# Decoder layer on eight cores: fewer weight casts at the start, and one load of each key and value weight in the first slot

**Profiler page.** How to read it: one execution, slowest core, us unless ns; L and a number is a source line. 1 busy time by engine, 2 the same in 40 slices (tenths; PEclk the granted TensorE clock), 3 DMA queues, 4 the chain that set the end, 5 groups by cost and what they waited for, 6 DMA issues and landing times.

```text
span 3163.1 us, 52166 instructions; the slowest of 8 cores (3132.9 to 3163.1 us)
## 1 busy us (share of the span) xinstructions
PE 2521.8 (80%) x14152; PEld 1044.1 (33%) x14152; DVE 1449.7 (46%) x2264; ACT 1825.5 (58%) x1966; POOL 440.9 (14%) x464
## 2 busy tenths in 40 slices
PE   2346647878887899789987799888998998899867
PEld 1112223333333333233333333333333333333333
DVE  3254344455447443654426534445435344433435
ACT  1023325656655676557764677666775767777631
POOL 1010010011101111111102201102111111111112
PEclk9668778989998999989998999999999999999979
DMA  9945567557545453443545345443545344434423
GB/s 182 191 128 137 104 130 158 145 122 182 150 124 154 123 153 103 147 140 98 155 115 151 99 113 145 144 108 99 152 112 166 98 109 126 130 97 116 117 78 118
DMA packets 465627, 412.67 MB, mean 130 GB/s; under 512 B 259728, under 2 KB 343312, under 8 KB 463312
## 3 DMA queue, kind: packets, MB, share of 16 engines
q1 hardware_dynamic: 453040, 386.40, 44.3%
q0 software_dynamic: 12320, 22.94, 5.7%
HBM read 364.49 MB, written 85.46 MB: 142 GB/s over the span
## 4 chain that ended last, share of the span: by engine, by line
PE 59%; DVE 11%; DMA 10%; issue 9%; ACT 6%; SPq 2%; POOL 2%; DVEq 0%; ACTq 0%; POOLq 0%
PE ps L726 31%; PE ps L801 16%; PE ps L776 7%; ACT sb_pt L960 6%; DMA hres<-sb_row 2%; DMA wbf_cb<-w_cb 1%; PE ps L823 1%; DMA sb_esc<-sumd 1%; DMA ktd_own<-sb_kst 1%; DVE sb_stt L1005 1%; DVE sb_row L1128 1%; DVE sb_er L1078 1%; PE ps L833 1%; DVE sb_stt L1007 1%; PE ps L814 1%
## 5 line engine op out<-in xcount | busy, mean ns | idle before, releaser
L960 ACT ACTIVATE sb_pt<-ps,sb_bmr 128x1024 bf16<-128x1024 f32 (+3 forms) x1596 | 1611.1, 1060 | 1040.6 <-PE ps L776 843.3
L801 PE MATMUL ps<-sb_pt,sb_vbuf 128*128 128x512 bf16 (+3 forms) x3192 | 818.4, 380 | 126.2 <-DVE sb_er L1078 45.9
L726 PE MATMUL ps<-sb_xTt,sb_wr 128*128 128x512 bf16 (+1 forms) x2624 | 691.2, 392 | 47.4 <-DVE sb_rm L1222 11.4
L801 PEld LDWEIGHTS ps<-sb_pt,sb_vbuf 128*128 128x128 bf16 x3192 | 301.7, 100 | 493.7 <-issue 207.1
L1189 DVE COPY sb_tg<-ps 128x512 f32<-128x512 f32 x288 | 198.6, 690 | 508.1 <-PE ps L726 507.8
L776 PE MATMUL ps<-sb_QX,sb_kbuf 32*128 32x512 bf16 (+3 forms) x1610 | 310.6, 380 | 112.5 <-ACT sb_pt L960 64.5
L726 PEld LDWEIGHTS ps<-sb_xTt,sb_wr 128*128 128x128 bf16 x2624 | 236.4, 100 | 370.7 <-issue 156.6
L776 PE MATMUL ps<-sb_QT,sb_kbuf 32*128 32x512 bf16 (+3 forms) x1582 | 304.8, 380 | 60.6 <-ACT sb_pt L960 56.8
L726 PE MATMUL ps<-sb_xT,sb_wr 128*128 128x512 bf16 x992 | 278.8, 411 | 26.2 <-DVE sb_xT L1152 12.3
L1285 DVE SCALAR_TENSOR_TENSOR sb_mg<-sb_tg,ps 128x512 f32<-128x512 f32 x192 | 131.7, 686 | 139.4 <-PE ps L726 133.0
L996 ACT ACTIVATE sb_tg<-sb_tg,sb_bg 128x512 f32<-128x512 f32 x192 | 138.0, 720 | 83.8 <-DVE sb_tg L1189 83.6
(11 more groups left out here) (114 smaller groups left out, 2205.9 us busy)
## 6 DMA issues: line engine op xcount, KB each, us to landing
sb_wr<-wbf_cb SPq DMA_DIRECT2D x456, 256.0 KB, 3.6
sb_wbr<-wbf_br SPq DMA_DIRECT2D x64, 384.0 KB, 3.6
sb_row<-x_own SPq DMA_DIRECT2D x32, 512.0 KB, 5.0
sb_row<-x_oth SPq DMA_DIRECT2D x32, 512.0 KB, 4.9
sb_wv<-wbf_v SPq DMA_DIRECT2D x16, 1024.0 KB, 7.9
hres<-sb_row SPq DMA_DIRECT2D x32, 512.0 KB, 4.0
sb_er<-recd SPq DMA_DIRECT2D x64, 256.0 KB, 4.7
sb_row<-hres SPq DMA_DIRECT2D x32, 512.0 KB, 4.3
```

Of the source, the lines that this page charges most:

```text
L726: ins = e.matmul(out, lhsT=l, rhs=r, start=(n == 0), stop=(n == len(pairs) - 1))
L801: ins = e.matmul(ps[:, (4 + c) * 512 + lo:(5 + c) * 512], lhsT=vb[:, tile_of(s, half), c0:c0 + 128], rhs=pt[:, half, c * 512 + lo:(c + 1) ...
L960: e.activation(out=pt[:, half, :].rearrange("p (c q) -> p c q", c=2)[:, :, lo:CH], in_=ps[:, 2 * half * 512:(2 * half + 2) * 512].rearrang ...
```

**Starting point.**

| | us |
|---|---|
| median of the timed runs | 3171.49 |
| fastest and slowest of them | 3165.22, 3341.2 |
| the profiled execution's own time | 3164.71 |
| span of its slowest core | 3163.1 |
| PE busy in the span | 2521.8 (80%) |
| ACT busy | 1825.5 (58%) |
| DVE busy | 1449.7 (46%) |
| POOL busy | 440.9 (14%) |

**Reference program.**

```python
def reference(x, mem, ...):
    h = layer_norm(x, ln_in_g, ln_in_b)
    return hybrid_layer(h, mem, 0, w_in[0], ...)

def hybrid_layer(x, mem, ...):
    proj = jnp.einsum('bsd,de->bse', x, w_in)
    pool_u, pool_z, dq_, dk_, dv_, diff_z, mq_, mem_z, gates = parts
    pooled = causal_multiscale_pool(u)      # windows 2, 4, 8, 16
    pooled = jnp.einsum('bsgc,gce->bsge', pooled, pool_w).reshape(b, s, BRANCH_WIDTH) * pool_scale
    o_pool = pooled * jax.nn.silu(pool_z)
    att = differential_attention(q, k, v, lam)   # causal, distance penalty, two softmax maps
    att = rms_norm(att, diff_norm_g) * (1.0 - lam_init)
    o_diff = att.reshape(b, s, BRANCH_WIDTH) * jax.nn.silu(diff_z)
    mkv = jnp.einsum('bmd,de->bme', mem, w_mem_kv)
    o_mem = memory_cross_attention(mq, mk, mv).reshape(b, s, BRANCH_WIDTH) * jax.nn.silu(mem_z)
    o = jnp.stack([o_pool, o_diff, o_mem], axis=2)
    y = jnp.einsum('bsnc,ncd->bsnd', o, w_branch)
    g = jax.nn.sigmoid((gates + b_gate).reshape(b, s, N_BRANCH, d))
    merged = jnp.sum(g * y, axis=2)
    out = jnp.einsum('bsd,de->bse', merged, w_out)
    return layer_norm(DEEPNORM_ALPHA * x + out, ln_out_g, ln_out_b)
```

**Change tried.** The prologue does the keys of the own rows beside the norms of the other core's rows, then the keys of the other rows, the queries, and last the values of both. In slot 0 a key block and the wide value weight serve both sets of rows from one load. Three casts (keys, values, queries) go out at the start; the fourth goes out at the first item that needs the third, and each further one behind the last values step `V` that lies at least 100 items before its first use and at least 35 before the limit of the following cast. The load of the memory tokens (`memT`) goes in front of the cast that it is used with, and the two tensors of the output norm are loaded with the third slot's bias table.

```diff
--- before.py
+++ after.py
@@ -314,9 +314,11 @@
 
 
 def prologue_leads():
+
     ln = lead_ln(0, ("own", "oth"))
-    own = lead_kv(0, "own") + [("q", 0, hp) for hp in range(3)]
-    return ln[:15] + braid(own, ln[15:]) + lead_kv(0, "oth")
+    a = ln.index(("T", 0, "own", 3)) + 1
+    return (ln[:a] + braid([("k", 0, "own", hp) for hp in range(4)], ln[a:]) + [("k", 0, "oth", hp) for hp in range(4)]
+            + [("q", 0, hp) for hp in range(3)] + [("v", 0, st, tt) for st in ("own", "oth") for tt in range(4)])
 
 
 def plan_order(steps):
@@ -553,7 +555,7 @@
     def block_of(item):
         kind = item[0]
         if kind == "k":
-            return "k", item[1], item[3], item[2]
+            return ("k", item[1], item[3]) + (item[2:3] if item[1] else ())
         if kind == "z":
             return item[1:]
         if kind == "uh":
@@ -564,7 +566,7 @@
 
     def wide_of(item):
         if item[0] == "v":
-            return item[:3]
+            return item[:3] if item[1] else item[:2]
         if item[0] == "mv":
             return ("mv",)
         if item[0] == "out":
@@ -655,10 +657,12 @@
         c = ("br", dt_ // 4 * 4, dt_ // 4 * 4 + 4)
         NEED[c] = min(first, NEED.get(c, first))
     CASTS = sorted(NEED, key=NEED.get)
-    NFIRST = 4
-    CASTAT = {}
-    for i, c in enumerate(CASTS[NFIRST:]):
-        CASTAT.setdefault(NEED[CASTS[max(i - 2, min(i, 2))]], []).append(c)
+
+
+    NFIRST, CASTAT, room = 3, {NEED[CASTS[2]]: [CASTS[3]]}, len(ORDER)
+    for c in CASTS[:NFIRST:-1]:
+        room = min(room - 35, NEED[c] - 100)
+        CASTAT.setdefault(max(i for i, item in enumerate(ORDER[:room]) if item[0] == "V"), []).insert(0, c)
     for c in CASTS:
         S["cast", c] = es.enter_context(nc.semaphore("cast_" + "_".join(map(str, c))))
         N["cast", c] = Tally(16)
@@ -858,9 +862,9 @@
                 _, s, st, tt = item
                 src = rows_of(s, st)
                 if part == 0:
-                    wide(("v", s, st))
+                    wide(wide_of(item))
                     take(item, i)
-                w = wv[VNO["v", s, st] % 2]
+                w = wv[VNO[wide_of(item)] % 2]
                 group(item, psum(item), [(src[:, kc, tt * 128:(tt + 1) * 128], w[:, kc, :]) for kc in range(8)], part)
             elif kind in ("q", "mq", "u", "z", "g"):
                 src = xT if kind == "q" or item[1] == "dz" else xTt
@@ -1339,14 +1343,15 @@
         e.wait_ge(S["row", 1], N["row", 1][RUSES[1][0]])
         for c in CASTS[:NFIRST]:
             cast(c)
-        e.dma_start(out=memTb, in_=memT.rearrange("p (a b) -> p a b", b=256)).then_inc(S["mem"], 16)
-        N["mem"].mark("memT")
         e.wait_ge(dve, nDVE["expo"])
         for i, item in enumerate(ORDER):
             kind = item[0]
             if i in CASTAT:
-                e.wait_ge(pe, nPE[item])
+                e.wait_ge(pe, nPE["values", item[1].no] if kind == "V" else nPE[item])
                 for c in CASTAT[i]:
+                    if c == cast_of(("mk", 0)):
+                        e.dma_start(out=memTb, in_=memT.rearrange("p (a b) -> p a b", b=256)).then_inc(S["mem"], 16)
+                        N["mem"].mark("memT")
                     cast(c)
             if kind in ("ln1", "fin1"):
                 key = item[1:]
@@ -1491,6 +1496,12 @@
                 if i >= 2:
                     old = STEPS[i - 2][-1]
                     e.wait_ge(act, nACT["exp", old.no, old.halves[-1]])
+                if i == 2:
+                    e.wait_ge(S["gb"], N["gb"]["in"])
+                    e.dma_start(out=gout[:, :], in_=g_out).then_inc(S["gb"], 16)
+                    N["gb"].mark("gout")
+                    e.dma_start(out=bout[:, :], in_=b_out).then_inc(S["gb"], 16)
+                    N["gb"].mark("out")
                 e.dma_start(out=bmr[i % 2][:, :], in_=bm_d[i, :, :]).then_inc(S["bm", i % 2], 16)
                 N["bm", i % 2].mark(i)
 
@@ -1507,11 +1518,6 @@
             N["const"].mark(n if n < len(consts) - 1 else "all")
         for what in first[2:]:
             load(*what)
-        e.wait_ge(S["gb"], N["gb"]["in"])
-        e.dma_start(out=gout[:, :], in_=g_out).then_inc(S["gb"], 16)
-        N["gb"].mark("gout")
-        e.dma_start(out=bout[:, :], in_=b_out).then_inc(S["gb"], 16)
-        N["gb"].mark("out")
         for i in range(len(ORDER) + LAG):
             for _, (what, n) in BEGIN.get(i, []):
                 load(what, n)
```

**Estimate beforehand.** The prediction took the DMA engines to bound the opening before the first attention score. From 3171 us it took 60 us saved there and added 5 us for longer waits on small loads: 3116 us, range 3085 to 3150.

**Outcome.** The kernel now needs 0.76% less time.

| | before | after |
|---|---|---|
| median of the timed runs | 3169.66 us | 3142.96 us |
| ratio, with its 95% interval | | 0.9924 [0.9911, 0.9938] |
| the profiled execution, its own time | 3164.71 us | 3143.01 us |
| span of its slowest core | 3163.1 us | 3141.4 us |

The kernel became about 24 us faster by the ratio (0.0076 of 3170 us), within 2%. The forecast was 3116 us, a gain of 55 us; the measured time lies in the range that went with it, 3085 to 3150 us.

A forecast was written before the change was run, and what follows sets the result against it.

The forecast's parts named there:

- the opening is bounded by its DMA engines: Before the first score at 172.9 us: DMA busy share 0.96 from 100 to 150 us, TensorE working 18.3 of those 50 us.
- 60 us would go from the opening: Opening: casts 45 us, memory tokens 4.5, loads not repeated 7.3, output norm 3.7; first score near 112 us.
- the moved casts cost 5 us: After the opening: five casts paid again at DMA share 0.53, mostly hidden; 5 us allowed for longer waits on small loads.
- the 8.6 us that the forecast gave for one MB: First 175 us: software queue with nine casts takes 88.9 us of the engines for 10.36 MB, 8.6 us for one MB.
- The way to a slower kernel: Attention steps: some sixteen late casts each hold TensorE, say 8 us; 128 us lost, 3239 us; slower by over 2% 0.04.
- The sum with the measured terms: Whole kernel: forecast sum 3171 - 60 + 5 = 3116 us, the steady part of some 2,900 us unchanged.

**Why the prediction had the cause and missed the size.**

**The main cause.** The change removed little work from the DMA engines (the second loads of four key blocks and of the value weights, some 2 MB); above all it moved five weight casts and the memory tokens' load from an opening that waited for those engines to a stage that waits for them too, only less. The first attention score came 44.7 us earlier (average of eight cores), and 22 us of that were lost again by the 321st of the 1596 exponentials of the softmax, 23 by the last. That the loss is the bytes of the casts shows when they change: with all but three of the late casts cut to a quarter of their bytes, at the same places and with the same waits, the kernel took 3098.48 us instead of 3143. These 44 us are more than the loss, because the casts that stood beside the attention before the change shrank too, and the first score came 4.5 us earlier still. With each late cast made twice it took 3249.05 us.

**That the opening is bounded by its DMA engines, and the casts there make it long: right.** With only the casts and the memory tokens' load moved, and the order of the opening as before, the kernel ran at 0.9895 [0.9855, 0.9935] of the time before, as good, with two runs, as the whole change with 0.9924 [0.9911, 0.9938], and the first score came 50.4 us earlier. With only the order changed, and each weight loaded once, it ran at 0.9958 [0.994, 0.9975], the first score 14.3 us earlier.

**That 60 us would go from the opening: too much, 44.7 were measured.** The sum took every byte that leaves as time that leaves. That could hold only while the engines stay full, and they did not: their busy share, 0.96 from 100 to 150 us before, was 0.54 from 100 us to the first score after. The opening then waited for its chain instead. SyncE issues its transfers in one order, and it stood 10.9 us at the cast of the value weights, with the row stores and row loads of the next norms behind it; put later in the queue, that load let the transposes start 7.4 us and the first score 4.2 us earlier. It stood again at the cast of the fourth weight, a 9.5 us piece of the chain, with the stores of keys and values behind it; that cast at a quarter went with a first score 4.5 us earlier than in the changed kernel, and made twice with one 5.4 us later (averages of eight cores in one execution each). And the new order puts all eight value products last, so their stores and the loads of the first keys pass SyncE together: TensorE waited 12.9 us for the first score, and 7.7 us where the old order was kept. Which part of the 15 us each of these holds is not settled; they overlap.

**That the moved casts cost 5 us, because the DMA share there was 0.53: wrong, and the larger miss.** They cost 23 us, 4.2 us for one MB with the 5.5 MB (of 1024 KB) that were moved, about half of the 8.6 us that the forecast gave for one MB in the full opening. A mean share of 0.53 says that the engines have time left over, not that no one waits for them: while one load of 8 KB took 13.4 us with a cast in flight, the share was 1.00. From the 13th to the 73rd exponential the same work, with the same busy times and the same granted clock of 0.75, took 208.4 us instead of 183.5. In it each pair of heads sends its softmax sums to DRAM and back; VectorE waits for the legs of that trip, and TensorE, whose accumulators VectorE has yet to read, waits behind it. With five casts in the stretch instead of one the 8 KB load of the sums took 7.0 us to land instead of 2.7 (means over eight cores); with four of the five at a quarter 3.7, with ten 9.8. On the chain of waits these loads held 21.0 us instead of 4.6. From the 73rd to the 151st exponential five casts became one and the same work took 24.9 us less; from the 151st to the 321st four became ten and it took 22.8 us more. There the chain waited mostly for the loads of keys and values, 23.9 us instead of 1.5.

By the Trainium skill, "DMA: Bandwidth & Descriptors", section "Issuing engines are not separate DMA queues", transfers issued by SyncE and by GpSimd run on the same 16 engines and interleave. The traces agree: the casts stand in GpSimd's queue, the sums in SyncE's, and the sums' landing grew from 2.7 to 7.0 us. The same section of the Trainium skill calls the time of issuing usually small beside the transfer. Each issue is small here too, about half a microsecond against 2.0 to 3.6 us to landing; but between 115.1 and 124.9 us, at the end of the opening, the chain consists of seventeen of SyncE's issues in a row.

**The way to a slower kernel, that TensorE would wait for casts that come late: did not happen.** Behind the first score SyncE's queue never waited for a cast. The loss came through transfers that have nothing to do with the casts.

**The sum with the measured terms.** 3171 less 45 in the opening, plus 23 beside the attention, is 3149 us; measured were 3143. Both terms come from the two profiled executions, which took 3164.7 and 3143.0 us: 21.7 us apart, as 45 less 23 gives.

**What to carry to other kernels.**

Work that is moved out of a full stage is not paid off until the stage that receives it has been read for what it waits on: a chain of small round trips there makes bulk traffic cost time at half load. Take as the price of moved bytes a measured one (here 4 to 6 us for one MB beside the attention, against 8.6 in the full opening), and count the gain as the difference. And in a queue that issues in order, a load that waits for a slow producer belongs close to its use, for all behind it waits along.

**What the hardware showed that was not expected.**

The price of bulk traffic rises with its amount: 11.25 MB less gave 4.0 us for one MB, 18 MB more cost 5.9. The mean landing of an 8 KB load over eight cores was 3.7, 7.0 and 9.8 us as the software queue's traffic in the same work was 2.36, 4.72 and 8.91 MB: doubling the bulk from 2.36 MB nearly doubled what the small transfer paid, and the next doubling added less. The packets of SyncE's queue held the engines 3.5 to 3.8 us for one MB in all of these, so the small transfer most likely paid in waiting for its turn. And the stretch with a mean DMA share of 0.59 held 13.4 us at 1.00, with one cast in flight.
